# A hybrid decoder layer on 8 cores: a new planned order of its instructions, with idle-time matmuls ahead and transposes on TensorE in the last attention group

**Trace summary.** The page is one execution under the profiler, slowest core; times in us unless marked ns, Lnnn a source line. Parts: engine busy times, 40 slices in busy tenths (PEclk is TensorE's granted clock), DMA queues, the critical chain, the costliest instruction groups (busy, mean ns, idle before and its releaser), DMA issues.

```text
span 783.9 us, 14647 instructions; the slowest of 8 cores (779.5 to 783.9 us)
## 1 busy us (share of the span) xinstructions
PE 748.3 (95%) x4746; PEld 376.7 (48%) x4746; DVE 469.7 (60%) x697; ACT 389.7 (50%) x631; POOL 281.0 (36%) x309
## 2 busy tenths in 40 slices
PE   2899899999999999999999999999999999999996
PEld 1375444556565665444444444444444444444443
DVE  4766766635455446677788772232778778772223
ACT  6466443578788997454554451111454444441111
POOL 1442452220334445366664562100334444331000
PEclk9999999999999999999999999999999999999998
DMA  8999982117349567949897657163444444001321
GB/s 261 321 270 234 167 164 72 42 30 129 102 107 209 159 172 153 188 96 201 152 194 138 116 101 120 47 201 123 114 81 73 67 77 81 1 0 57 120 92 54
DMA packets 65098, 99.72 MB, mean 127 GB/s; under 512 B 38016, under 2 KB 43904, under 8 KB 64000
## 3 DMA queue, kind: packets, MB, share of 16 engines
q1 hardware_dynamic: 52336, 66.01, 31.1%
q0 software_dynamic: 12688, 32.77, 25.4%
HBM read 100.99 MB, written 16.78 MB: 150 GB/s over the span
## 4 chain that ended last, share of the span: by engine, by line
PE 88%; DVE 4%; issue 3%; ACT 2%; DMA 2%; POOL 1%; SPq 0%; DVEq 0%; ACTq 0%; POOLq 0%
PE ps L879 37%; PE ps L992 18%; PE ps L773 8%; PE ps L831 7%; PE ps L708 6%; PE ps L613 5%; PE ps L791 4%; PE ps L985 1%; PE ps L778 1%; DMA MEM<-MEM 1%; DVE MEM L524 1%; DVE MEM L620 1%; PE ps L736 1%; DMA MEM<-x 1%; DVE MEM L892 0%
## 5 line engine op out<-in xcount | busy, mean ns | idle before, releaser
L879 PE MATMUL ps<-MEM 128*128 128x512 bf16 x1408 | 306.2, 379 | 2.6 <-DVE MEM L840 1.1
L879 PEld LDWEIGHTS ps<-MEM 128*128 128x128 bf16 x1408 | 137.3, 98 | 168.6 <-issue 4.6
L889 ACT ACTIVATE MEM<-ps,MEM 128x1024 f32<-128x1024 f32 x88 | 106.1, 1206 | 140.0 <-PE ps L879 137.3
L787 ACT ACTIVATE MEM<-ps 128x512 bf16<-128x512 f32 (+1 forms) x320 | 147.8, 546 | 33.8 <-PE ps L773 14.0
L915 POOL TENSOR_TENSOR MEM<-MEM 128x1024 bf16<-128x1024 f32 x44 | 103.5, 2352 | 124.4 <-DVE MEM L902 81.3
L892 DVE SCALAR_TENSOR_TENSOR MEM<-ps,MEM 128x1023 f32<-128x1023 f32 x88 | 112.8, 1282 | 51.3 <-ACT MEM L889 50.8
L992 PE MATMUL ps<-MEM 128*128 128x512 bf16 x660 | 142.8, 379 | 0.0
L895 DVE SCALAR_TENSOR_TENSOR MEM<-ps,MEM 128x1022 f32<-128x1022 f32 x88 | 112.6, 1281 | 8.0
L773 PE MATMUL ps<-MEM 72*128 72x512 bf16 (+1 forms) x320 | 101.5, 348 | 4.3 <-DMA MEM<-MEM 2.1
L992 PEld LDWEIGHTS ps<-MEM 128*128 128x128 bf16 x660 | 64.6, 98 | 77.8
L546 POOL TENSOR_SCALAR MEM<-MEM 128x1 f32<-128x1 f32 x63 | 12.1, 192 | 196.6 <-ACT MEM L997 118.8
(11 more groups left out here) (94 smaller groups left out, 604.4 us busy)
## 6 DMA issues: line engine op xcount, KB each, us to landing
MEM<-w_up_r POOLq DMA_DIRECT2D x44, 512.0 KB, 5.9
MEM<-x SPq DMA_DIRECT2D x32, 512.0 KB, 5.9
x1s<-MEM SPq DMA_DIRECT2D x16, 512.0 KB, 5.1
MEM<-x1s SPq DMA_DIRECT2D x16, 512.0 KB, 4.6
out<-MEM SPq DMA_DIRECT2D x15, 512.0 KB, 2.6
MEM<-w_down POOLq DMA_DIRECT2D x22, 256.0 KB, 7.5
MEM<-w_qk SPq DMA_DIRECT2D x4, 1024.0 KB, 14.8
MEM<-w_vu SPq DMA_DIRECT2D x4, 1024.0 KB, 19.6
```

The source lines that it names most:

```text
L787: op("act", lambda e, c0=c0, u=u, p=p: e.activation(out=PT[p][:, c0:512], in_=bk[u.ids[0]][:, c0:512], func=AF.Exp, scale=SCALE), rd=u.b, ...
L879: mm = op("pe", lambda e, c=c, half=half, pr=pr, ws=ws, tb=tb: e.matmul(bk[pr.ids[tb]], lhsT=wu[ws][:, c, half * 128:(half + 1) * 128], rh ...
L889: op("act", lambda e, pr=pr, ch=ch, ts=ts: e.activation(out=tA[ts], in_=ps(pr)[:, :], func=AF.Identity, scale=cwb[:, ch, 2:3], bias=cwb[:, ...
```

**Timings so far.**

| | us |
|---|---|
| time before, median of 3 runs | 785.96 (785.31 to 786.47) |
| the profiled execution's own time | 785.43 |
| its span, core 7 (slowest) | 783.9 |
| span of the other cores | 779.5 to 783.8 |
| TensorE busy in that span | 748.3 (95%) |
| VectorE / ScalarE / GpSimd busy | 469.7 / 389.7 / 281.0 |
| chain that ended last | TensorE 88%, VectorE 4%, issue 3%, ScalarE 2%, DMA 2% |

**Reference program.**

```python
# x: (8, 2048, 1024) float32; 8 attention heads x 64; 4 pooling groups x 128; D_FF = 2816
h = rmsnorm(x, norm_mix_pre)
q, k, v, u = split(h @ w_in)                 # 512 columns each
y_attn = moba_attention(rope(q), rope(k), v) # causal; each query sees its own block of 256 keys
                                             # and the top 3 past blocks by q . mean(k of block)
y_pool = pool_mixer(u, w_pool, b_pool, pool_scale)  # trailing means over 2/4/8/16 minus the token
x = x + rmsnorm(concat([y_attn, y_pool]) @ w_out, norm_mix_post)
h = rmsnorm(x, norm_ffn_pre)
a = causal_depthwise_conv3(h @ w_up) + conv_b       # 1024 -> 5632
x = x + rmsnorm((silu(a[..., :2816]) * a[..., 2816:]) @ w_down, norm_ffn_post)
```

**Change tried.** The scheduler: every operation that is not TensorE's is planned with a seeded random delay of up to 0.3 us before its users may start, a weight cast on VectorE is planned at 0.45 us instead of 0.20 us, and the planned DMA rates and start times differ. So all streams come in another order, and the ScalarE/VectorE choices change. The operations: 88 matmuls of 256 columns on a zeroed tile, of lowest priority, are added ahead of the work; in attention group 3 the two-head result is transposed by four TensorE transposes and a copy out of PSUM instead of a transposing DMA; the first two up-projection units also depend on the output projection of tile 7, and a unit's second half follows its first half's first matmul; the up-projection's weight buffers 0 to 3 change places; the x tiles of group 3 are loaded after the q and k of group 1; and the Newton step of the last tile has two chained operations instead of three, with two scaled copies of the argument made beside it.

```diff
--- before.py
+++ after.py
@@ -23,6 +23,9 @@
 EPS = 1e-6
 SCALE = DH ** -0.5
 COMPUTE = ("pe", "act", "dve", "pool")
+WARM = 88
+SEED, SHAKE = 21, 0.3
+PE_Y = 3
 P_LEAD, P_VU, P_ATT, P_PREP, P_SEC1, P_FFN = -1000000, 500000, 0, 1000000, 2000000, 3000000
 
 
@@ -83,6 +86,7 @@
         self.ops = []
         self.order = 0
         self.base = 0
+        self.rng = np.random.default_rng(SEED)
 
     def _collect(self, eng, rd, wr, wp, deps):
         ds = list(deps)
@@ -97,6 +101,7 @@
         return ds
 
     def _add(self, o, raw, rd, wr, wp, prio=None):
+        o["shake"] = SHAKE * float(self.rng.random()) if "pe" not in o["alts"] else 0.0
         seen = set()
         o["raw"] = [d for d in raw if id(d) not in seen and not seen.add(id(d))]
         o["idx"] = self.order
@@ -129,7 +134,7 @@
             return occ, occ + 0.119
         if eng == "dve":
             k = dict(x2=1920.0, x8=120.0).get(kind, 960.0)
-            occ = 0.068 + n / k + dict(ptr=0.12, acc=0.2).get(kind, 0.0)
+            occ = 0.45 if kind == "cast" else 0.068 + n / k + dict(ptr=0.12, acc=0.2).get(kind, 0.0)
             return occ, occ + 0.085
         if eng == "pool":
             if kind == "one":
@@ -237,7 +242,9 @@
             free_at[e] = t + o["cost"]
             if o["kind"] == "dma":
                 busy = any(line[q] > t + 1.5 for q in line if q != e)
-                rate = self.CAST if o["cast"] else self.RATE * (0.7 if t < 3.0 else 1.0)
+                rate = self.CAST if o["cast"] else self.RATE * (0.8 if t < 3.0 else 0.95)
+                if e == "sp" and 31.0 < line[e] < 52.0:
+                    rate *= 0.78
                 if o["turn"]:
                     line[e] = max(line[e], t + 1.2) + o["nbytes"] / (0.5 * rate)
                     fin = max(line[e], free_at[e]) + 4.0
@@ -245,11 +252,12 @@
                     line[e] = max(line[e], t + 1.2) + o["nbytes"] / rate
                     fin = max(line[e], free_at[e]) + 7.5
                 else:
-                    line[e] = max(line[e], t + (1.2 if t > 3.0 else 3.0)) + o["nbytes"] / (rate * (0.6 if busy else 1.0))
+                    line[e] = max(line[e], t + (1.2 if t > 3.0 else 2.2)) + o["nbytes"] / (rate * (0.6 if busy else 1.0))
                     fin = max(line[e], free_at[e] + 0.8) + 0.8
             else:
                 fin = t + o["dur"]
             o["t0"], o["t1"] = t, fin
+            fin += o["shake"]
             self.est = max(self.est, fin)
             out[e].append(o)
             for u in o["uses"]:
@@ -412,7 +420,7 @@
         uring = b16v(aPL + 1024, 1280).rearrange("p (t n) -> p t n", t=5)
         diffs = [b16v(aPL + 2304 + i * 256, 256) for i in range(2)]
         PT = [b16v(aPT + i * 256, 256) for i in range(8)]
-        wu = [b16v(a, 1024).rearrange("p (c n) -> p c n", c=8) for a in (aPL, aPL + 1024, aQT, aQT + 1024, aPT, aPT + 1024)]
+        wu = [b16v(a, 1024).rearrange("p (c n) -> p c n", c=8) for a in (aQT, aQT + 1024, aPL, aPL + 1024, aPT, aPT + 1024)]
         aCS = carve(128)
         cst = b16v(aCS, 128).rearrange("p (a n) -> p a n", a=2)
         ident, tri = cst[:, 0, :], cst[:, 1, :]
@@ -473,6 +481,13 @@
         def zero_rows(a, name, deps=()):
             op("dve", lambda e: e.memset(MEM[64:72, a:a + 2048], 0.0), wr=[buf(name)], deps=deps, n=1650)
 
+        zt, wk = stg[0][0], buf("stg0_0")
+        op("dve", lambda e: e.memset(f32v(aST, 256), 0.0), wr=[wk], n=256)
+        warm = Use(ALL8)
+        for i in range(WARM):
+            o = op("pe", lambda e: e.matmul(bk[warm.ids[0]][:, 0:256], lhsT=zt[:, 0:128], rhs=zt[:, 0:256], start=True, stop=True),
+                   rd=[wk], **W(i == 0, warm.b[0]))
+            o["prio"], o["alts"]["pe"] = 9000000 + i, (o["alts"]["pe"][0], 0.15, 0.11)
         zero_rows(aQT, "QTm0")
         zero_rows(aKT, "KTind0")
         ones = float(np.array([0x3F803F80], np.uint32).view(np.float32)[0])
@@ -525,7 +540,7 @@
                                                                 scalar2=None, op0=ALU.mult),
                     act=lambda e, c=c, dst=dst: e.activation(out=dst, in_=st_[:, c, :], func=AF.Copy,
                                                              scale=gcol[:, c:c + 1])),
-                    256, dict(dve="x2", act="sb"), rd=[sb, buf("gcol")], **W(first, db))
+                    256, dict(dve="cast", act="sb"), rd=[sb, buf("gcol")], **W(first, db))
 
         for tt in range(4):
             first_x(tt)
@@ -810,9 +825,24 @@
                         in1=rec[:, r, :].unsqueeze(2).to_broadcast([128, 4, 64]), op=ALU.mult),
                        rd=[pb.b[0], rcb], n=256, **W(r == 0, ybb))
                     if r == 1:
-                        dma("sp", "yt%d" % k, [(HY[:, h // 2, G * 512:(G + 1) * 512].rearrange("p (q n) -> p q n", q=4),
-                                                yb[k].rearrange("p q n -> p (q n)"))],
-                            rd=[ybb], wp=[yT_b[G]], nbytes=131072, turn=True)
+                        if G < PE_Y:
+                            dma("sp", "yt%d" % k, [(HY[:, h // 2, G * 512:(G + 1) * 512].rearrange("p (q n) -> p q n", q=4),
+                                                    yb[k].rearrange("p q n -> p (q n)"))],
+                                rd=[ybb], wp=[yT_b[G]], nbytes=131072, turn=True)
+                            continue
+                        tu = Use([(3,), (2,), (1,), (0,)])
+                        for qb in range(4):
+                            op("pe", lambda e, qb=qb, k=k, tu=tu: e.transpose(
+                                out=bkh[tu.ids[0]][:, qb * 128:qb * 128 + 128], in_=yb[k][:, qb, :], identity=ident),
+                               rd=[ybb, buf("cst")], n=128, slack=0.3, **W(qb == 0, tu.b[0]))
+                        dst = HY[:, h // 2, G * 512:(G + 1) * 512]
+
+                        def src(tu=tu):
+                            return bkh[tu.ids[0]][:, 0:512]
+
+                        sc.either(dict(act=lambda e, dst=dst, src=src: e.copy(out=dst, in_=src()),
+                                       dve=lambda e, dst=dst, src=src: e.tensor_copy(out=dst, in_=src())),
+                                  512, dict(dve="x2"), rd=tu.b, wp=[yT_b[G]])
 
 
         x1w = [None] * NT
@@ -822,6 +852,7 @@
             return PS[u.ids[0] // 2]
 
         last_sec = []
+        sec_mm = {}
 
         def sec1(tt):
             G, s, u = tt // 4, tt % 4, Use(HIP if tt < 12 else ALLP)
@@ -833,6 +864,7 @@
                         rhs=w_out_sb[:, c, dh * 512:(dh + 1) * 512], start=(c == 0), stop=(c == 7)),
                        rd=[yT_b[G], buf("w_out%d" % dh)], deps=last_sec if c == 0 else (), **W(c == 0, u.b[dh]))
             last_sec[:] = [mm]
+            sec_mm[tt] = mm
             xb, nb, xsb = buf("xn%d" % (tt % 2)), buf("n1a%d" % (tt % 2)), buf("xs%d" % s)
             op("act", lambda e: e.activation(out=n1a[tt % 2], in_=ps(u)[:, :], func=AF.Square, accum_out=sq[1][:, tt:tt + 1]),
                rd=u.b, wr=[nb, buf("sq1_%d" % tt)], n=1024, kind="acc")
@@ -874,6 +906,7 @@
                     pr = Use(HIP if u < 8 else ALLP)
                     ts = u % 4
                     ch = p + NPAIR * half
+                    lead = None
                     for c in range(8):
                         for tb in range(2):
                             mm = op("pe", lambda e, c=c, half=half, pr=pr, ws=ws, tb=tb: e.matmul(
@@ -881,9 +914,10 @@
                                 rhs=HY[:, c, g * 1024 + tb * 512:g * 1024 + tb * 512 + 512],
                                 start=(c == 0), stop=(c == 7)),
                                rd=[buf("wu%d" % ws)] + hT2_b[8 * g + 4 * tb:8 * g + 4 * tb + 4],
-                               deps=unit + (last_exp if 4 <= u < 8 else []) if c == tb == 0 else (),
+                               deps=unit + (last_exp if 4 <= u < 8 else []) + ([sec_mm[7]] if u < 2 else []) if c == tb == 0 else ([lead] if c == 0 else ()),
                                **W(c == 0, pr.b[tb]))
                             first = first or mm
+                            lead = mm if c == tb == 0 else lead
                     unit = [mm]
                     pb = pr.b
                     op("act", lambda e, pr=pr, ch=ch, ts=ts: e.activation(
@@ -943,23 +977,27 @@
                    rd=[buf("sqx%d" % i)] + parts, wr=[buf("part%d" % i)], n=1)
                 parts = [buf("part%d" % i)]
                 if i < 2:
-                    op("dve", lambda e, i=i, a=a, n=n: e.tensor_tensor(out=n1[:, a:a + n], in0=srcs[i][0](),
-                                                                       in1=g_fpost[:, a:a + n], op=ALU.mult),
+                    op("dve", lambda e, i=i, a=a, n=n: e.scalar_tensor_tensor(
+                        out=n1[:, a:a + n], in0=srcs[i][0](), scalar=-0.125, in1=g_fpost[:, a:a + n], op0=ALU.mult, op1=ALU.mult),
                        rd=[srcs[i][1], buf("g3")], wr=[nb[i]], n=n)
             v, I32 = T(2), mybir.dt.int32
-            y, t, w_ = T(4), T(5), T(6)
```

(26 more changed lines are left out.)

**Predicted.** TensorE was taken to bound the kernel, busy for 748.3 of 783.9 us. The terms summed as 2.7 + 1.3 + 2 + 1.3 + 0.5 - 0.9 = 6.9 us, so 779.0 us, between 773.0 and 786.0 us.

**Outcome.** The kernel now needs 0.8% less time.

The changed kernel takes 0.992 of the time of the kernel before (95% interval 0.9893 to 0.9946), some 6.3 us less; its profiled execution took 778.44 us with a span of 776.9 us on the slowest core, core 3. In the two profiles the slowest span went from 783.9 to 776.9 us (core 1 took 776.9 us too), the fastest from 779.5 to 771.1 us. The profiled execution is the fastest of the six of the changed kernel that are compared (778.44 to 782.61 us), so the two profiles show a little too much: over all executions compared, here and beside the experiments, the mean span of the eight cores is 782.0 us before and 775.4 us after, 6.6 us less. Some executions are longer by two per cent or more, with a lower granted clock on cores of one die, and no figure here is taken from those.

A forecast was written before the change was run, and what follows sets the result against it.

The forecast's parts named there:

- The cold start: First 32 q/k matmuls: added matmuls keep TensorE at work, so they take 7.2 instead of 9.91 us, about 2.7 us less.
- The casts: Next unit's 1.25 us wait for VectorE weight casts: planning at true cost moves some to ScalarE, 1.3 us; DMA caps it.
- 80 to 100 us: 2.1 us idle and a clock of 0.91, worth 1.8 us; an order with slack for late transfers wins about half, 2 us.
- The step to the up-projection: Attention to up-projection, 2.6 us idle between 300 and 350 us: transposes on TensorE avoid a late transfer, 1.3 us.
- Their cost: The 16 transposes on TensorE cost it some 0.9 us; eight ran in 0.46 us when warm.
- The Newton steps: An operation starts every 0.27 us; three fewer in the chain, two more beside it, save about 0.5 us.
- The way to the other side: Replanned attention may wait for exponentials or buffers several times, giving 789 us; slower was given 0.13.

**Why the prediction was right, and where its terms were off.**

The main cause of the 0.8% is two parts of the change that are both needed: this one new order of all streams, and the transposes on TensorE in attention group 3, which let that order pass from attention to the up-projection without waiting for a transfer. On the mean of six cores TensorE loses 37.5 us in the first 300 us instead of 42.7 us, and 1.5 us between 300 and 350 us instead of 4.1 us (lost is what is left of a stretch when the columns of its matmuls are taken off at one per cycle of 2.4 GHz). Neither part alone gained anything: the new planner with the old operations took 1.0066 of the time before, the new operations with the old planner 1.0055, and the changed kernel with only the transposing DMA put back 1.002. Together they take 0.992.

- **The forecast**, 779.0 us or 6.9 us less, by a sum of five gains and one cost. Measured were some 6.3 us by the ratio, 6.6 us in the mean span over all executions, and 7.0 us in the slowest span of the two profiles. That the sum held is in part luck: the first 60 us gave 1.5 us where 4.0 us were forecast, and that was made good by the step to the up-projection (2.6 us for 1.3 us) and by 1.2 us between 100 and 300 us, which the forecast did not name.
- **The cold start, 2.7 us:** mis-sized. The step was that matmuls on zeros keep TensorE's clock up, so that the first 32 q/k matmuls take 7.2 instead of 9.91 us and the gain stays. They did take 7.07 us on five cores of eight, but the gain stayed on three. On core 3, the slowest, they took 9.96 us again: TensorE still waited 2.50 us for a normalised tile and 1.25 us for the copy of its transposes just before them, and the granted clock was 0.50 from 20 to 24 us. On core 1, which ended as late, they took 7.07 us, but attention began at 50.48 us, and at 50.37 us with the added matmuls left out, because TensorE then waited for weight casts and for what stands behind them on VectorE: the last weights of the next projection landed only at 47.6 us (issued at 21.2 us, 26.4 us to landing). With the added matmuls alone left out the kernel took 0.9887 (0.9829 to 0.9945), which is no slower.
- **The casts, 1.3 us:** about right on core 3, where the waits for weight casts up to 60 us fell from 3.7 to 2.6 us, but not on core 1, where they stayed at 3.8 us. At the unit that the forecast named, the second of the q/k projection, they fell only from 1.25 to 1.05 us on core 3.
- **80 to 100 us, 2 us:** right. The loss between 60 and 100 us fell from 4.7 to 2.2 us, and in the window of 80 to 100 us TensorE is busy for 20.00 us on the slowest core at a granted clock of 1.00, instead of 17.93 us at 0.91. The longest wait of TensorE there on core 7 of the kernel before was for a transfer, and it is gone:
```profile
PE ps L773 <- DMA MEM<-MEM: 2.1, 1, 2.1
```
This one is the planner's: the old operations under the new planner lose 1.1 us in this stretch and another seed 2.4 us, the new operations under the old planner 3.6 us.
- **The step to the up-projection, 1.3 us:** the direction right, the size and the mechanism not. The loss between 300 and 350 us fell from 4.1 to 1.5 us, 2.6 us. The forecast said that the transposes on TensorE avoid a late transfer. In the kernel before that transfer took 14.5 us to land on core 4, but nobody waited for it, since 85 up-projection matmuls (18.51 us) stood ahead of its user; on every core the longest waits of TensorE were for VectorE (core 4; L840 is the scaling of the output projection, L899 and L806 are small operations on VectorE):
```profile
PE ps L879 <- DVE MEM L840: 1.1, 1, 1.1
PE ps L879 <- DVE MEM L899: 0.8, 2, 0.6
PE ps L879 <- DVE MEM L806: 0.7, 1, 0.7
```
It is the new order that would have waited: with the transposing DMA in it, a transpose took 16.24 us to land on core 4, TensorE waited 9.2 us there, and the mean of six cores lost 11.7 us in this stretch. In the new order the transposes on TensorE are so worth 10.2 us of this stretch in the profiles and 7.8 us of the mean span over all executions (783.2 against 775.4 us), far more than the 2.6 us between the traces of before and after.
- **Their cost, 0.9 us:** as forecast, by the columns: TensorE's work went from 721.8 to 722.7 us. No run timed it by itself. The Trainium skill, "TensorE: Matmul & The Clock Gate", Part 4 (PE-mode transpose), says that such a transpose puts its result in PSUM and needs a copy after it. The trace agrees: the copy of the last pair, here on ScalarE, took 0.48 us on the chain and the output projection started 0.14 us behind it.
- **The Newton steps, 0.5 us:** right. From the end of the last matmul to the final multiply-add 3.27 us pass instead of 3.87 us, 0.60 us.
- **The way to the other side:** the forecast named an order with new waits in attention, 789 us. Such an order is what the new planner makes of the old operations: 1.0066 of the time before. Its largest wait was not for exponentials but for a transfer, 5.8 us on one core at the output projection, and it stands where attention ends.

Four things stay open. Which part of the new planning (the delays, the cast cost, the DMA figures) ends the wait between 80 and 100 us was not tried apart. The other changed operations (the later loads of x, the weight buffers that changed places) were not taken out alone. In the runs of each part alone some cores wait 0.9 to 3.7 us between 200 and 300 us for nothing that the profile shows. And the order is a draw: another seed took 0.9943 (0.9909 to 0.9978), with a mean span of 778.5 us over all executions, so 3.5 of the 6.6 us stay with it and the other 3.1 us belong to this one order. In the first 300 us that seed loses 41.2 us, and the old operations under the new planner 41.8 us, not much less than the 42.7 us before.

**What to carry to other kernels.**

A new order must be judged with the operations it orders: a transfer that is late but hidden becomes a wait as soon as its user moves forward, so look in the trace at how long each transfer took to land, not only at what was waited for. The Trainium skill, "DMA: Bandwidth & Descriptors", Rules for kernel authors, says to issue a DMA early, compute, and wait for it late. The trace agrees: the kernel before had 18.51 us of matmuls ahead of the user of its last transpose and did not wait for it, and the new order with that DMA had 7.07 us of them and waited 9.2 us. Matmuls on zeros ahead of the work bought nothing here: on the core that ended last the clock fell again in the waits between them and the work, and on another the time won was lost to weights that landed late. And one order from a seeded draw shows what that order does, not what the planner does: try a second seed.

**What the runs showed of the hardware.**

The time of a transposing DMA of 128 KB inside the core's memory was anything from 2.5 to over 16 us. On core 4 of the kernel with that DMA put back, one that was issued at 287.9 us landed 2.5 us later, with a DMA share of 0.29 in between; the last one, issued at 308.82 us, took 16.24 us, with shares of 0.98 and 1.01 in the windows from 300 to 320 us and a load of x issued 0.4 us ahead of it on the same queue. Which of the other transfers held it up was not tried. The median of all 36 transposing DMAs of the changed kernel on core 3, of 128 and 256 KB, is 3.1 us (queue, operation, count, median us to landing):
```profile
MEM<-MEM SPq DMA_TRANSPOSE x36, 3.1
```
A wait costs more than its length: around the end of the wait of 9.2 us TensorE's granted clock averaged 0.57 (320 to 330 us), so the lower level, 1.2 GHz, stood for much of it, and the ten matmuls right after it took 3.96 us, where ten of the same took 2.32 us in the changed kernel:
```profile
325.19 3.96 PE L862 MATMUL ps<-MEM 128*128 128x512 bf16 x10 [9.22 <-DMA MEM<-MEM]
```
```profile
317.09 2.32 PE L862 MATMUL ps<-MEM 128*128 128x512 bf16 x10
```
